# A second warm-up of TensorE, two matmul groups taken in turns, and another order of the loads, in one layer of a hybrid decoder

## The chip, the cores and the metric

The program runs on the 8 NeuronCores of one Trainium2 chip, two dies of four cores. Every core runs the same program on its own data; nothing passes between cores. A time is the device time of the slowest core in microseconds. Beside the runs there is one profiled execution of the program: its trace holds every instruction of each engine (TensorE, called PE in the rows, with PEld for its weight loads; VectorE, DVE; ScalarE, ACT; GpSimd, POOL; SyncE, SP, which here issues all loads) and every transfer. "us" are microseconds, and times of the trace count from the first instruction of the core.

## The reference

One layer of a decoder with two branches, for a prompt of 1024 tokens and for 8 samples of 8 new tokens each, all in float32:

```python
h = _rms_norm(x, attn_norm_g)
z = h @ w_in
q, k, v, a, g = jnp.split(z, [D_ATTN, 2 * D_ATTN, 3 * D_ATTN, 3 * D_ATTN + D_CONV], axis=-1)
q = _rms_norm(q.reshape(N, T, N_HEADS, HEAD_DIM), q_norm_g)
k = _rms_norm(k.reshape(N, T, N_HEADS, HEAD_DIM), k_norm_g)
attn, k_state, v_state = attend(q, k, v)
u = a * jax.nn.sigmoid(g)
c = _causal_depthwise(jnp.concatenate([conv_left, u], axis=1), conv_w, conv_b)
c = jax.nn.silu(_layer_norm(c, conv_ln_g, conv_ln_b))
x = x + jnp.concatenate([attn, c], axis=-1) @ w_out
h = _rms_norm(x, ffn_norm_g)
x = x + (jax.nn.silu(h @ w_gate) * (h @ w_up)) @ w_down
```

The model width is 1024, with 8 heads of 64, 512 convolution channels and a feed-forward width of 2816. `attend` is a dilated window attention over three patterns. The outputs are the layer's result, the keys and values, and the last 30 columns of u.

## The kernel before

Each core has 128 prompt tokens (every second one of a quarter) and one sample of 8 tokens. Its x has 712 columns: 418 of tokens that only serve as keys and values ("key half", columns 0 to OTH), and 294 (OTH to NCOL) for which the GLU is needed as well. x lies with the model width on the partitions, in KT = 8 tiles of 128. Weights come as a stream of pieces of 128x1024 float32 (512 KB), numbered in the order of use: 0 to 7 the GLU's a and gate columns (four channel groups c, two sides each), 8 to 11 the queries, 12 to 15 the values, 16 to 19 the keys, then the output projection and the feed-forward layer.

The GLU, value and key products are done in parts, for precision. ScalarE rounds a piece or a tile of x to a high part (`high`, L835; `xa_high`, L839, for the 294 columns; `xb_high`, L843, for the key half), and a second engine takes the remainder as low part (`low`, L1061 on VectorE, L456 on GpSimd for piece 0; `x_low`, L1066 on VectorE). TensorE then adds three products for each of the 8 tiles: high by high, high by x low, low by high. One GLU group (one piece) is thus 24 matmuls of 294 columns; each of its groups has a PSUM bank of its own.

All order is written out by hand: each engine runs one list of instructions, with semaphore counts that it waits for. SyncE issues the loads in the order of its list; an entry that must wait (a piece whose buffer is still read) holds up all behind it. Buffers for raw pieces are six (RAWS), so piece n waits for the low part of the piece six before it.

The start runs like this. TensorE multiplies a constant 13 times (L529, "warm-up"). Loads come in the order x tiles 0 and 1, piece 0, x tiles 2 to 7, pieces 1 to 4, two key loads of two tiles each, piece 5, two key loads, two small loads, pieces 6, 7 and 12, 13. Group 0 (L549) uses a tile of x as soon as it is cut, high by high first, the low part of the weights last; group 1 goes by parts. Groups 2 to 7 run through `mm3` (L513 to L515). In the middle of group 7, L560 to L564 take the column sums of the squares of x, as products with a constant matrix: they wait until all squares are added (`x_ac2` at 4) and until ScalarE has read the first four GLU banks (`ag_raw` at 4, `take_glu`, L881), as the sums use two of these banks.

Squares: ScalarE squares all 712 columns of each of the 8 tiles (`x_square`, L850). GpSimd adds the first four (L485), VectorE the last four and the two halves (`add_squares`, L1085, L1088). The mean square of the sums goes through a root on ScalarE (L890) and a reciprocal on VectorE (L1113) and scales the GLU (L1125 and following), the convolution and all that follows.

After the groups come the four query products (L518), two value tiles (L591 to L593, `vals`), the sums of the query squares (L731), six key tiles (`keys`) with their turns, and further value tiles, mixed with the attention's scores (L644), turns and sums. The layer norm of the convolution takes two column sums through TensorE (`ln_sums`, L706): the first for the mean, the second for the variance, which VectorE prepares at L1311. The value tile between them is split by x tiles around the second sum. The rest of the time, from the projection on, is the feed-forward layer (L518).

Of the kernel before, what the change touches and what calls it, by code (L numbers as in the profile page):

```python
# [88 lines left out]
def raw_slot(n):  # L89

    return SPLIT.index(n) % RAWS
# [8 lines left out]
LO_POOL = [0]  # L100
LO_DVE = [n for n in SPLIT if n not in LO_POOL]
# [8 lines left out]
def layer(nc, w_stream, xT, small_d, mats_d, stT, mask_p, mask_s, kT_c, v_c, cache_k, cache_v,  # L110
          yT_out, ko, vo, uo, so, nk_old, nv_old):
    with ExitStack() as ctx:
# [18 lines left out]
        def sem(name):  # L131
            return ctx.enter_context(nc.semaphore(name))
# [96 lines left out]
        w_hi, w_lod, w_lop, w_used = sem("w_hi"), sem("w_lo_by_vector"), sem("w_lo_by_pool"), sem("w_used")  # L229
# [24 lines left out]
        def lo_done(n):  # L254

            return (w_lop, LO_POOL.index(n) + 1) if n in LO_POOL else (w_lod, LO_DVE.index(n) + 1)

# [97 lines left out]
        def _(sp):  # L355
# [22 lines left out]
            def load_x(k, n, c0, c1, done):  # L378
                sp.dma_start(xr[:, k:k + n, c0:c1], xT[k:k + n, :, c0:c1].rearrange("k p n -> p k n")).then_inc(done, 16)  # L379
# [9 lines left out]
            for j in range(1, 4):  # L389
                load_x(2 * j, 2, OTH, NCOL, xa_in[j])  # L390
            for n in range(1, 4):
                piece(n)
            piece(4)
            load_x(0, 2, 0, OTH, xb_in[0])
            load_x(2, 2, 0, OTH, xb_in[1])
            piece(5)
            load_x(4, 2, 0, OTH, xb_in[2])
            load_x(6, 2, 0, OTH, xb_in[3])
            sp.dma_start(mats[:], mats_d).then_inc(mats_in, 16)
            sp.dma_start(ust[:, :, 0:PADC], stT).then_inc(st_in, 16)  # L400
            for n in (6, 7, N_V, N_V + 1):
                piece(n)
# [46 lines left out]
        def _(pool):  # L449
# [3 lines left out]
            def low(n):  # L453
                w = cut_piece(n)
                pool.wait_ge(w_hi, SPLIT.index(n) + 1)
                pool.tensor_tensor(w[:, 1, :], raw[:, raw_slot(n), :], w[:, 0, :].bitcast(F32),  # L456
                                   ALU.subtract).then_inc(w_lop, 1)

# [19 lines left out]

            low(0)

            for k in range(1, KT // 2):
                pool.wait_ge(x_sq, k + 1)
                if k >= 2:
                    pool.wait_ge(x_ac, k - 1)
                pool.tensor_tensor(acc[:], acc[:], xq[:, (k - 1) % 2], ALU.add).then_inc(x_ac, 1)  # L485
# [23 lines left out]
        def _(pe):  # L509
# [18 lines left out]
            for _ in range(13):  # L528
                pe.matmul(bank(7, P), ones_c[:], ones_c[:], start=True, stop=True)  # L529
# [6 lines left out]
            by_part = [(part, x_part, k) for part, x_part in ((0, 0), (0, 1), (1, 0)) for k in range(KT)]  # L536
            as_inputs_come = []
            for k in range(KT + 2):
                as_inputs_come += [(0, 0, k)] * (k < KT) + [(0, 1, k - 2)] * (k >= 2)
                as_inputs_come += [(1, 0, 2 * k - 12), (1, 0, 2 * k - 11)] * (k >= 6)  # L540
            for side, steps in enumerate((as_inputs_come, by_part)):
                n = N_AG + side
                pe.wait_ge(w_hi, n + 1)
                for i, (part, x_part, k) in enumerate(steps):
                    if (part, k) == (1, 0):
                        cut(n)
                    if side == 0 and part == 0:
                        pe.wait_ge((xa_hi, xa_lo)[x_part], k + 1)
                    last = pe.matmul(bank(n, NAG), w_part(n, part, k), x2[:, k, x_part, OTH:NCOL], start=(i == 0),  # L549
                                     stop=(i == len(steps) - 1))  # L550
                last.then_inc(w_used, 1)
# [195 lines left out]
            vals(4, range(4))  # L747
            pe.wait_ge(ln_cs, 2)
            ln_sums(7, ln_vv)
            vals(4, range(4, KT))  # L750
# [71 lines left out]
        def _(act):  # L822
# [36 lines left out]
            for k in range(2, KT):  # L859
                xa_high(k)  # L860
            for n in range(1, 5):
                high(n)
            for k in range(KT // 2):
                xb_high(k)
                x_square(k)
            high(5)
            x_square(4)
            x_square(5)
            high(6)
            x_square(6)  # L870
            x_square(7)
            high(7)
# [184 lines left out]
        def _(dve):  # L1057
            def low(n):
                w = cut_piece(n)
                dve.wait_ge(w_hi, SPLIT.index(n) + 1)  # L1060
                dve.tensor_tensor(w[:, 1, :], raw[:, raw_slot(n), :], w[:, 0, :].bitcast(F32),  # L1061
                                  ALU.subtract).then_inc(w_lod, 1)
# [11 lines left out]
            for n in range(1, 5):  # L1074
                low(n)
            for k in range(KT // 2):
                x_low(k, 0, OTH, xb_hi, xb_lo)

            def add_squares(i):

                if i:
                    dve.wait_ge(x_ac2, i)
                if i < KT // 2 - 1:
                    dve.wait_ge(x_sq, KT // 2 + 2 + i)
                    dve.tensor_tensor(acc2[:], acc2[:], xq2[:, i], ALU.add).then_inc(x_ac2, 1)  # L1085
                else:
                    dve.wait_ge(x_ac, KT // 2 - 1)
                    dve.tensor_tensor(acc[:], acc[:], acc2[:], ALU.add).then_inc(x_ac2, 1)  # L1088

            low(5)  # L1090
            add_squares(0)
            low(6)
            add_squares(1)
            add_squares(2)
            low(7)
            add_squares(3)
# [399 lines left out]
```

## Time and profile before

| | |
|---|---|
| runs | 285.21, 286.7 and 307.07 us, median 286.7 |
| profiled execution | 284.78 us |
| span of its slowest core, shown in the rows | 282.8 us (281.5 to 282.8 over the 8 cores) |
| TensorE busy | 274.2 us, 97% of the span |
| VectorE, ScalarE, GpSimd busy | 127.0, 110.9, 53.0 us |
| mean granted clock of TensorE | 0.988 on six of eight cores (one at 0.994) |
| chain that ended last | TensorE 87%, transfers 5%, VectorE 3%, SyncE's issuing 2%, ScalarE 2% |

The span is counted from the first to the last instruction of the program on the core; the execution's time has about 2 us around it. Busy time is no measure of what an engine decides: TensorE is busy in nearly every slice, so the places where it is idle, or busy at the lower granted clock, are what can be read as lost.

### The profile page before, as it was taken

Reading aid. Unit: us, or ns where it says so; the run is one execution under the profiler, and the core shown is the slowest. Engines: PE = TensorE matmul, PEld = TensorE weight load, DVE = VectorE, ACT = ScalarE, POOL = GpSimd, SP = SyncE. Lnnn points to the kernel's source line nnn. Section 1 sums busy time; section 2 is a strip of 40 time slices with the busy share of each in tenths; the row PEclk is TensorE's granted clock in tenths of the full one; section 3 lists DMA queues with packets and bytes.
Section 4 is the critical chain, followed back from the end, with each engine's and each line's share of the span. In section 5 each row is a group of like instructions: output and inputs, shape, how many; then the busy total and the mean of one; then the engine's idle time right before and its main releaser. Section 6 shows DMA issues by size and latency. Waiting matters only on the chain.

```text
span 282.8 us, 5200 instructions; the slowest of 8 cores (281.5 to 282.8 us)
## 1 busy us (share of the span) xinstructions
PE 274.2 (97%) x2068; PEld 250.4 (89%) x2068; DVE 127.0 (45%) x283; ACT 110.9 (39%) x240; POOL 53.0 (19%) x95
## 2 busy tenths in 40 slices
PE   6799899999999999899999999999999999999996
PEld 6699799888786876486899999999999999999996
DVE  1578968789999984747503131111111111000000
ACT  3759985496579543795705330000000000000000
POOL 0307021049478800000000021110111111000000
PEclk9599999999999999999999999999999999999999
DMA  7999994999998196006997999999999999860000
GB/s 157 299 317 322 320 318 156 265 323 336 158 176 163 45 283 203 0 0 121 300 334 140 260 333 333 338 341 291 304 279 269 309 264 290 289 172 20 12 10 20
DMA packets 22615, 62.70 MB, mean 222 GB/s; under 512 B 4152, under 2 KB 9016, under 8 KB 22464
## 3 DMA queue, kind: packets, MB, share of 16 engines
q1 hardware_dynamic: 22592, 62.38, 75.9%
q8 instruction: 16, 0.26, 0.4%
q14 instruction: 7, 0.06, 0.0%
HBM read 61.13 MB, written 5.44 MB: 235 GB/s over the span
## 4 chain that ended last, share of the span: by engine, by line
PE 87%; DMA 5%; DVE 3%; SPq 2%; ACT 2%; issue 0%
PE ps L518 51%; PE ps L591 8%; PE ps L593 8%; PE ps L592 8%; DMA xr<-in_xT 5%; PE ps L701 2%; PE ps L668 2%; PE ps L644 2%; DVE x L1066 1%; PE ps L513 1%; SPq L361 1%; PE ps L515 1%; PE ps L514 1%; DVE ring L1061 1%; PE ps L614 1%; SPq L379 1%
## 5 line engine op out<-in xcount | busy, mean ns | idle before, releaser
L518 PE MATMUL ps<-h,whole 128*128 128x136 f32 x512 | 60.0, 279 | 0.0
L518 PEld LDWEIGHTS ps<-h,whole 128*128 128x128 f32 x512 | 59.6, 190 | 0.0
L503 POOL TENSOR_TENSOR s<-sl,r 128x136 f32<-128x136 f32 x22 | 10.4, 473 | 128.9 <-ACT sl L1049 128.9
L1049 ACT ACTIVATE sl<-gt 128x136 f32<-128x136 f32 x22 | 7.0, 316 | 65.9 <-DVE gt L1365 65.8
L591 PE MATMUL ps<-ring,x 128*128 128x512 f32 (+1 forms) x72 | 29.0, 402 | 0.0
L592 PE MATMUL ps<-ring,x 128*128 128x512 f32 (+1 forms) x72 | 28.4, 395 | 0.0
L593 PE MATMUL ps<-ring,x 128*128 128x512 f32 (+1 forms) x72 | 28.4, 395 | 0.0
L518 PE MATMUL ps<-acts,whole 128*128 128x136 f32 x224 | 26.3, 279 | 0.0
L518 PEld LDWEIGHTS ps<-acts,whole 128*128 128x128 f32 x224 | 26.1, 190 | 0.0
L518 PE MATMUL ps<-h,raw 128*128 128x136 f32 x192 | 22.6, 279 | 0.0
L518 PEld LDWEIGHTS ps<-h,raw 128*128 128x128 f32 x192 | 22.4, 190 | 0.0
L1368 DVE TENSOR_TENSOR acts<-ps,s 128x136 f32<-128x136 f32 x22 | 6.6, 300 | 32.5 <-PE ps L518 29.5
L1371 DVE TENSOR_TENSOR y<-ps,y 128x136 f32<-128x136 f32 x8 | 2.4, 300 | 38.4 <-PE ps L518 38.4
L1365 DVE TENSOR_TENSOR gt<-ps,r 128x136 f32<-128x136 f32 x22 | 6.6, 299 | 29.1 <-PE ps L518 29.0
L1061 DVE TENSOR_TENSOR ring<-raw,ring 128x1024 fp32r<-128x1024 f32 x13 | 17.6, 1359 | 4.2 <-ACT ring L835 4.2
L473 POOL TENSOR_TENSOR cv<-cv,prod 128x128 f32<-128x128 f32 x30 | 15.2, 508 | 19.5 <-ACT prod L937 19.5
L937 ACT ACTIVATE prod<-u,small 128x128 f32<-128x128 f32 x58 | 18.4, 390 | 0.0
L473 POOL TENSOR_TENSOR cvo<-cvo,prod 128x128 f32<-128x128 f32 x28 | 17.0, 607 | 5.3 <-ACT prod L937 5.3
L593 PEld LDWEIGHTS ps<-ring,x 128*128 128x128 f32 (+1 forms) x72 | 13.0, 180 | 3.7
L592 PEld LDWEIGHTS ps<-ring,x 128*128 128x128 f32 (+1 forms) x72 | 13.0, 180 | 3.4
L591 PEld LDWEIGHTS ps<-ring,x 128*128 128x128 f32 (+1 forms) x72 | 13.0, 180 | 3.4
L835 ACT ACTIVATE ring<-raw 128x1024 fp32r<-128x1024 f32 x14 | 14.6, 1053 | 3.2 <-DMA raw<-in_w_stream 3.2
(175 smaller groups left out, 465.6 us busy)
## 6 DMA issues: line engine op xcount, KB each, us to landing
whole<-in_w_stream SPq DMA_DIRECT2D x52, 512.0 KB, 8.2
raw<-in_w_stream SPq DMA_DIRECT2D x42, 512.0 KB, 8.3
out_nk_old<-in_cache_k SPq DMA_DIRECT2D x4, 512.0 KB, 16.4
out_nv_old<-in_cache_v SPq DMA_DIRECT2D x4, 512.0 KB, 19.2
xr<-in_xT SPq DMA_DIRECT2D x4, 418.0 KB, 14.1
ckT<-in_kT_c SPq DMA_DIRECT2D x1, 1536.0 KB, 12.7
cvv<-in_v_c SPq DMA_DIRECT2D x1, 1536.0 KB, 10.0
xr<-in_xT SPq DMA_DIRECT2D x4, 294.0 KB, 7.1
```

The source lines that it names most:

```text
L473: pool.tensor_tensor(dst, dst, prod[:, i % PRODS, :], ALU.add).then_inc(cp_a, 1)
L503: pool.tensor_tensor(s2[:, f % 2, :], sl[:, f % 2, :], r2[:], ALU.mult).then_inc(g_s2, 1)
L518: return pe.matmul(bank(b, NTOK), whole_slot(n)[:, k * P:(k + 1) * P], x, start=first, stop=last)
L591: pe.matmul(out[0:w], h, wh, start=(k == 0), stop=False)
L592: pe.matmul(out[0:w], h, wl, start=False, stop=False)
L593: last = pe.matmul(out[0:w], l, wh, start=False, stop=(k == KT - 1))
L835: act.activation(cut_piece(n)[:, 0, :], raw[:, raw_slot(n), :], ACT.Copy).then_inc(w_hi, 1)
L937: act.activation(dst if j == 1 else prod[:, i % PRODS, :], src, ACT.Copy, scale=w).then_inc(cp_p, 1)
L1049: act.activation(sl[:, f % 2, :], gt[:, f % 2, :], ACT.Silu).then_inc(g_si, 1)
L1061: dve.tensor_tensor(w[:, 1, :], raw[:, raw_slot(n), :], w[:, 0, :].bitcast(F32), ALU.subtract).then_inc(w_lod, 1)
L1365: dve.tensor_tensor(gt[:, i, :], bank(gate_bank(f), NTOK), r2[:], ALU.mult).then_inc(g_t, 1)
L1368: dve.tensor_tensor(acts[:, f, :], bank(up_bank(f), NTOK), s2[:, i, :], ALU.mult).then_inc(g_av, 1)
```

## The change

TensorE gets seven more warm-up products after the first two x tiles are cut. Piece 1 is loaded ahead of x tiles 4 to 7, and cut (high and low) in between them. Groups 0 and 1 are computed in turns, by two or four x tiles each (`first_pieces`). The low part of piece 0 and the adding of the first four squares go from GpSimd to VectorE, which now adds all squares. The four key loads go in turns with pieces 5, 6 and 7, ahead of the two small loads, and ScalarE's and VectorE's lists for squares, key tiles and pieces 5 to 7 are put in that order. In the attention, the value tile with number 4 is no longer split around the variance sum.

```diff
--- before.py
+++ after.py
@@ -97,8 +97,6 @@
 NWHOLE = len(WHOLE)
 
 
-LO_POOL = [0]
-LO_DVE = [n for n in SPLIT if n not in LO_POOL]
 DVE_CT = 2
 
 PRODS = 12
@@ -226,7 +224,7 @@
         xa_in, xb_in = [sem(f"xa_in{j}") for j in range(4)], [sem(f"xb_in{j}") for j in range(4)]
         raw_in = [sem(f"raw_in{r}") for r in range(RAWS)]
         whole_in = [sem(f"whole_in{r}") for r in range(2 * RING)]
-        w_hi, w_lod, w_lop, w_used = sem("w_hi"), sem("w_lo_by_vector"), sem("w_lo_by_pool"), sem("w_used")
+        w_hi, w_lo, w_used = sem("w_hi"), sem("w_lo"), sem("w_used")
         mem_s = sem("memsets")
         t_in = sem("table_in")
         xa_hi, xa_lo, xb_hi, xb_lo, x_sc, x_sq, x_ac, x_ac2, x_ss, x_ms, x_cs, x_ek, x_rt, x_rs, x_rc = (sem(f"x_{n}") for n in (
@@ -253,7 +251,7 @@
 
         def lo_done(n):
 
-            return (w_lop, LO_POOL.index(n) + 1) if n in LO_POOL else (w_lod, LO_DVE.index(n) + 1)
+            return w_lo, SPLIT.index(n) + 1
 
         def cut_piece(n):
             slot = ring_slot(n)[0]
@@ -386,19 +384,19 @@
             sp.dma_start(small[:], small_d).then_inc(small_in, 16)
             load_x(0, 2, OTH, NCOL, xa_in[0])
             piece(0)
-            for j in range(1, 4):
+            load_x(2, 2, OTH, NCOL, xa_in[1])
+            piece(1)
+            for j in range(2, 4):
                 load_x(2 * j, 2, OTH, NCOL, xa_in[j])
-            for n in range(1, 4):
+            for n in range(2, 5):
                 piece(n)
-            piece(4)
-            load_x(0, 2, 0, OTH, xb_in[0])
-            load_x(2, 2, 0, OTH, xb_in[1])
-            piece(5)
-            load_x(4, 2, 0, OTH, xb_in[2])
-            load_x(6, 2, 0, OTH, xb_in[3])
+            for j in range(4):
+                load_x(2 * j, 2, 0, OTH, xb_in[j])
+                if j < 3:
+                    piece(5 + j)
             sp.dma_start(mats[:], mats_d).then_inc(mats_in, 16)
             sp.dma_start(ust[:, :, 0:PADC], stT).then_inc(st_in, 16)
-            for n in (6, 7, N_V, N_V + 1):
+            for n in (N_V, N_V + 1):
                 piece(n)
             for n in (N_Q, N_Q + 1):
                 whole_piece(n)
@@ -450,12 +448,6 @@
             pool.memset(ones_c[:], 1.0 / DC).then_inc(mem_s, 1)
             pool.memset(neg_half, -0.5).then_inc(mem_s, 1)
 
-            def low(n):
-                w = cut_piece(n)
-                pool.wait_ge(w_hi, SPLIT.index(n) + 1)
-                pool.tensor_tensor(w[:, 1, :], raw[:, raw_slot(n), :], w[:, 0, :].bitcast(F32),
-                                   ALU.subtract).then_inc(w_lop, 1)
-
             taps_done = 0
 
             def taps(count):
@@ -476,14 +468,6 @@
                         pool.tensor_tensor(cv[:, c, TS:NTOK], cv[:, c, TS:NTOK], cvo[:, c, :], ALU.add).then_inc(cp_m, 1)
                     taps_done += 1
 
-            low(0)
-
-            for k in range(1, KT // 2):
-                pool.wait_ge(x_sq, k + 1)
-                if k >= 2:
-                    pool.wait_ge(x_ac, k - 1)
-                pool.tensor_tensor(acc[:], acc[:], xq[:, (k - 1) % 2], ALU.add).then_inc(x_ac, 1)
-
             pool.wait_ge(x_ac2, KT // 2)
             pool.memset(qb[:], 0.0).then_inc(q_z, 1)
 
@@ -525,30 +509,44 @@
 
 
             pe.wait_ge(mem_s, 1)
-            for _ in range(13):
-                pe.matmul(bank(7, P), ones_c[:], ones_c[:], start=True, stop=True)
+            def warm(count):
+                for _ in range(count):
+                    pe.matmul(bank(7, P), ones_c[:], ones_c[:], start=True, stop=True)
+
+            warm(13)
+            pe.wait_ge(xa_hi, 2)
+            warm(7)
 
             def glu(c, side, k):
                 n = N_AG + 2 * c + side
                 return mm3(bank(n, NAG), n, k, x2[:, k, :, OTH:NCOL], k == 0, k == KT - 1)
 
 
-            by_part = [(part, x_part, k) for part, x_part in ((0, 0), (0, 1), (1, 0)) for k in range(KT)]
-            as_inputs_come = []
-            for k in range(KT + 2):
-                as_inputs_come += [(0, 0, k)] * (k < KT) + [(0, 1, k - 2)] * (k >= 2)
-                as_inputs_come += [(1, 0, 2 * k - 12), (1, 0, 2 * k - 11)] * (k >= 6)
-            for side, steps in enumerate((as_inputs_come, by_part)):
-                n = N_AG + side
-                pe.wait_ge(w_hi, n + 1)
-                for i, (part, x_part, k) in enumerate(steps):
-                    if (part, k) == (1, 0):
-                        cut(n)
-                    if side == 0 and part == 0:
+            def first_pieces(n, ks, part):
+
+                for k in ks:
+                    for x_part in range(2 - part):
                         pe.wait_ge((xa_hi, xa_lo)[x_part], k + 1)
-                    last = pe.matmul(bank(n, NAG), w_part(n, part, k), x2[:, k, x_part, OTH:NCOL], start=(i == 0),
-                                     stop=(i == len(steps) - 1))
-                last.then_inc(w_used, 1)
+                        last = pe.matmul(bank(n, NAG), w_part(n, part, k), x2[:, k, x_part, OTH:NCOL],
+                                         start=(k == 0 and part == 0 and x_part == 0),
+                                         stop=(k == KT - 1 and part == 1))
+                return last
+
+            pe.wait_ge(w_hi, 1)
+            first_pieces(0, (0, 1), 0)
+            first_pieces(0, (2, 3), 0)
+            cut(0)
+            first_pieces(0, (0, 1, 2, 3), 1)
+            pe.wait_ge(w_hi, 2)
+            first_pieces(1, (0, 1, 2, 3), 0)
+            first_pieces(0, (4, 5), 0)
+            first_pieces(0, (4, 5), 1)
+            first_pieces(1, (4, 5), 0)
+            cut(1)
+            first_pieces(1, (0, 1, 2, 3, 4, 5), 1)
+            for n in range(2):
+                first_pieces(n, (6, 7), 0)
+                first_pieces(n, (6, 7), 1).then_inc(w_used, 1)
             for c in range(1, CT):
                 for side in range(2):
                     cut(2 * c + side)
@@ -744,10 +742,9 @@
             pe.wait_ge(v_ev, 4)
             ln_sums(7, ln_mm)
             turn_sample_probs()
-            vals(4, range(4))
+            vals(4)
             pe.wait_ge(ln_cs, 2)
             ln_sums(7, ln_vv)
-            vals(4, range(4, KT))
             scores(2)
             turn_probs(1)
             pe.wait_ge(ln_v, 1)
@@ -856,20 +853,28 @@
             xa_high(0)
             xa_high(1)
             high(0)
-            for k in range(2, KT):
+            xa_high(2)
+            xa_high(3)
+            high(1)
+            for k in range(4, KT):
                 xa_high(k)
-            for n in range(1, 5):
+            for n in range(2, 5):
                 high(n)
-            for k in range(KT // 2):
-                xb_high(k)
-                x_square(k)
+            x_square(0)
+            x_square(1)
             high(5)
+            xb_high(0)
+            x_square(2)
+            x_square(3)
+            high(6)
+            xb_high(1)
             x_square(4)
             x_square(5)
-            high(6)
+            high(7)
             x_square(6)
             x_square(7)
-            high(7)
+            xb_high(2)
+            xb_high(3)
 
             for k in range(KT):
                 act.activation(xs[:, k, :], xr[:, k, S_AT:NCOL], ACT.Copy, scale=g1s[:, k:k + 1]).then_inc(x_sc, 1)
@@ -1059,7 +1064,7 @@
                 w = cut_piece(n)
                 dve.wait_ge(w_hi, SPLIT.index(n) + 1)
                 dve.tensor_tensor(w[:, 1, :], raw[:, raw_slot(n), :], w[:, 0, :].bitcast(F32),
-                                  ALU.subtract).then_inc(w_lod, 1)
+                                  ALU.subtract).then_inc(w_lo, 1)
 
             def x_low(k, c0, c1, cut_, done):
                 dve.wait_ge(cut_, k + 1)
@@ -1071,29 +1076,40 @@
             dve.tensor_scalar(qg8, qgs, -DH ** -0.5, None, ALU.mult).then_inc(q_g, 1)
             for k in range(KT):
                 x_low(k, OTH, NCOL, xa_hi, xa_lo)
-            for n in range(1, 5):
+                if k in (1, 5):
+                    low(k // 4)
+            for n in range(2, 5):
                 low(n)
-            for k in range(KT // 2):
-                x_low(k, 0, OTH, xb_hi, xb_lo)
-
-            def add_squares(i):
-
-                if i:
-                    dve.wait_ge(x_ac2, i)
-                if i < KT // 2 - 1:
-                    dve.wait_ge(x_sq, KT // 2 + 2 + i)
-                    dve.tensor_tensor(acc2[:], acc2[:], xq2[:, i], ALU.add).then_inc(x_ac2, 1)
-                else:
-                    dve.wait_ge(x_ac, KT // 2 - 1)
-                    dve.tensor_tensor(acc[:], acc[:], acc2[:], ALU.add).then_inc(x_ac2, 1)
-
+
+            def add_first_squares(k):
+
+                dve.wait_ge(x_sq, k + 1)
+                if k >= 2:
+                    dve.wait_ge(x_ac, k - 1)
+                dve.tensor_tensor(acc[:], acc[:], xq[:, (k - 1) % 2], ALU.add).then_inc(x_ac, 1)
+
+            def add_last_squares(k):
+                dve.wait_ge(x_sq, k + 1)
+                if k >= 6:
+                    dve.wait_ge(x_ac2, k - 5)
+                dve.tensor_tensor(acc2[:], acc2[:], xq2[:, k - 5], ALU.add).then_inc(x_ac2, 1)
+
+            add_first_squares(1)
             low(5)
-            add_squares(0)
+            x_low(0, 0, OTH, xb_hi, xb_lo)
+            add_first_squares(2)
+            add_first_squares(3)
             low(6)
-            add_squares(1)
-            add_squares(2)
+            x_low(1, 0, OTH, xb_hi, xb_lo)
+            add_last_squares(5)
             low(7)
-            add_squares(3)
+            add_last_squares(6)
+            add_last_squares(7)
+            dve.wait_ge(x_ac, 3)
+            dve.wait_ge(x_ac2, 3)
+            dve.tensor_tensor(acc[:], acc[:], acc2[:], ALU.add).then_inc(x_ac2, 1)
+            x_low(2, 0, OTH, xb_hi, xb_lo)
+            x_low(3, 0, OTH, xb_hi, xb_lo)
             for k in range(KT // 2, KT):
                 x_low(k, 0, OTH, xb_hi, xb_lo)
 
```

## Rows read from the trace of the kernel before

**Rows 1.** Waits of TensorE after 31 us: who waited for whom, us in total, times, longest.

```profile
PE ps L706 <- DVE lr L1311: 0.9, 1, 0.9
```

**Rows 2.** Three windows: length, busy us (instructions) of each engine, granted clock, transfer share, GB/s.

```profile
5.71:8.52 2.81, 0.01 (x2) 0.00 (x1) 0.96 (x2) 1.92 (x3) 0.00 (x0) 0.85 0.89 239
11.20:14.40 3.20, 3.19 (x12) 2.80 (x12) 2.54 (x7) 2.03 (x3) 0.00 (x0) 0.50 1.00 305
18.58:28.35 9.77, 9.77 (x74) 9.69 (x72) 7.76 (x7) 7.89 (x13) 5.16 (x3) 1.00 1.00 319
```

**Rows 3.** Timeline of TensorE: start, us, engine, line, operation, count [idle before].

```profile
0.99 4.72 PE L529 MATMUL ps<-ones_c 128*128 128x128 f32 x26 [0.99 <-POOL cols L451]
...
29.86 0.41 PE L513 MATMUL ps<-x,ring 128*128 128x294 f32 x1 [1.35 <-DVE ring L1061]
...
38.13 0.41 PE L560 MATMUL ps<-acc,ones_c 128*128 128x148 f32 x2
...
48.83 0.48 PE L591 MATMUL ps<-ring,x 128*128 128x512 f32 x1
...
60.09 1.08 PE L731 MATMUL ps<-qsq,mats 128*128 128x272 f32 x4
...
116.12 0.50 PE L706 MATMUL ps<-lr,ones_c 128*128 128x136 f32 x2 [0.86 <-DVE lr L1311]
```

**Rows 4.** Timeline of ScalarE from 7 to 41 us.

```profile
7.41 1.06 ACT L835 ACTIVATE ring<-raw 128x1024 fp32r<-128x1024 f32 x1 [0.84 <-DMA raw<-in_w_stream]
9.02 2.02 ACT L839 ACTIVATE x<-xr,small 128x294 fp32r<-128x294 f32 x4 [0.55 <-DMA xr<-in_xT]
...
12.98 1.06 ACT L835 ACTIVATE ring<-raw 128x1024 fp32r<-128x1024 f32 x1 [0.25 <-DMA raw<-in_w_stream]
14.86 1.06 ACT L835 ACTIVATE ring<-raw 128x1024 fp32r<-128x1024 f32 x1 [0.82 <-DMA raw<-in_w_stream]
...
20.26 0.64 ACT L843 ACTIVATE x<-xr,small 128x418 fp32r<-128x418 f32 x1 [1.39 <-DMA xr<-in_xT]
20.81 0.78 ACT L850 ACTIVATE acc<-xr 128x712 f32<-128x712 f32 x1
...
31.48 2.49 ACT L875 ACTIVATE xs<-xr,small 128x136 f32<-128x136 f32 x8
33.87 0.40 ACT L881 ACTIVATE ta<-ps 128x294 f32<-128x294 f32 x1
...
40.53 0.45 ACT L890 ACTIVATE rroot<-rr 128x294 f32<-128x294 f32 x1 [0.38 <-DVE rr L1102]
```

**Rows 5.** Timelines of VectorE, and of GpSimd (one row, its three adds).

```profile
9.59 3.82 DVE L1066 SCALAR_TENSOR_TENSOR x<-xr,small,x 128x294 fp32r<-128x294 f32 x6 [2.46 <-ACT x L839]
14.07 1.23 DVE L1061 TENSOR_TENSOR ring<-raw,ring 128x1024 fp32r<-128x1024 f32 x1 [0.66 <-ACT ring L835]
...
27.06 2.75 DVE L1061 TENSOR_TENSOR ring<-raw,ring 128x1024 fp32r<-128x1024 f32 x1
29.73 0.89 DVE L1085 TENSOR_TENSOR acc<-acc,xq 128x712 f32<-128x712 f32 x1
...
41.94 1.98 DVE L1113 RECIPROCAL rstd<-rroot 128x294 f32<-128x294 f32 x1
...
62.60 1.49 DVE L1061 TENSOR_TENSOR ring<-raw,ring 128x1024 fp32r<-128x1024 f32 x1 [0.76 <-ACT ring L835]
...
120.84 0.90 DVE L1278 CUSTOM_DVE_ANT_0 probs<-ps,mkp 128x712 f32<-128x712 f32 x1 [1.03 <-PE ps L644]
...
22.90 5.82 POOL L485 TENSOR_TENSOR acc<-acc,xq 128x712 f32<-128x712 f32 x3 [11.99 <-ACT xq L850]
```

**Rows 6.** Loads issued: names, queue, count, KB each, median us to landing.

```profile
raw<-in_w_stream SPq DMA_DIRECT2D x42, 512.0 KB, 8.3
...
xr<-in_xT SPq DMA_DIRECT2D x4, 418.0 KB, 14.1
...
xr<-in_xT SPq DMA_DIRECT2D x4, 294.0 KB, 7.1
```

## The prediction

> **What bounds the kernel now.** I first asked the list of waits who keeps TensorE idle. After 31 us there is one line, 0.9 us [rows 1]; the rest is back-to-back matmuls, so a part moved on another engine is worth only what it takes from TensorE's own line. The other losses lie before 31 us, so the windows came next [rows 2]. In 5.71 to 8.52 TensorE has nothing to do and the granted clock falls; 11.20 to 14.40 is dense at the lower level (1.2 GHz), 12 matmuls of 294 columns in 3.20 us, 0.267 each; 18.58 to 28.35 is dense at the upper level (2.4 GHz), 72 in 9.77 us, 0.136 each. In TensorE's timeline [rows 3] the reader is to see the 1.35 us stall at 29.86, the sums of squares at 38.13, the values' start at 48.83, and the restart at 116.12 after 0.86 idle. From 48.83 to the span's end at 282.8 only that wait remains. The gain is what the first 48.83 us give, plus what becomes of 0.86. The timelines of ScalarE, VectorE and GpSimd [rows 4, 5] and the sizes of the loads [rows 6] say how early TensorE can be fed.
>
> **First two groups.** Gone are the waits in by-part order; added are 7 warm-ups, and 48 matmuls stay 48. ScalarE has the first x half cut at 6.57 (0.84 before the row at 7.41) and piece 0's high part at 8.47 [rows 4]. The 13 warm-ups are 26 records in 4.72 us [rows 3], 0.36 us each over both clock levels; the later 7 thus take at most 2.5 us, and some 1.3 if all ran at the upper level. They start at 6.57 and end between 7.9 and 9.1. What they can cost is small: 4 matmuls (0.54) follow, and the next x tile is not cut before 9.55. I take zero, upper end 0.1.
>
> Piece 1 moves ahead of x tiles 4 to 7. From 9.02 to 12.98 two x loads of 294 KB and one piece of 512 KB landed [rows 4, 6], 278 KB/us, so piece 1 lands at 9.02+512/278 = 10.9, the next x load at 11.9, the last at 13.0. ScalarE: tiles 2 and 3 to 10.05, piece 1 to 12.0, tiles 4 and 5 to 13.0, 6 and 7 to 14.0. VectorE takes over the low part of piece 0 from GpSimd, 1.23 by its own rows [rows 5], to 9.7, then low parts of x at no more than 3.82/6 = 0.64: tiles 2 and 3 to 11.0, tile 5 at 13.7, piece 1 to 14.95, tiles 6 and 7 to 16.2. TensorE at 0.136 follows: group 0's tiles 2 and 3 to 11.1, its low parts to 11.7, group 1 from 12.0 to 13.1, tiles 4 and 5 to 14.6, group 1's low parts 14.95 to 15.8, tile 7 from 16.2, end at 17.3. Piece 2 lands as before, same bytes ahead of it; high part to 15.92, low part from 16.2 to 17.45 [rows 4, 5]. The third group starts at **17.45**, against 18.58 now.
>
> The clock is the unknown. If it falls once more and is down from 11 to 14.5, as the second window shows it [rows 2], 9 instead of 16 matmuls fit in 12.0 to 14.5 and the rest packs densely behind: 14.5+27x0.136 = 18.2, a loss of 0.75. The lower end is nothing lost, the upper is rival (b). The trace's nearest rows are an idle of 2.81 before a fall [rows 2], and a stall of 1.35 at 29.86 without one (1.00 in the window that ends with it). The longest new wait is 0.5, nearer to the second; I take the upper level and keep 18.2 for the range.
>
> **The stall at 29.86.** VectorE's low part of piece 5 took 2.75 there against 1.23 elsewhere, beside GpSimd's adds [rows 5]. The order of key half and pieces changes too: 319 GB/s [rows 2] are 311 KB/us, and after the first key load lands at 20.26, piece 5 comes at 21.9, then key load, piece 6 at 24.9, key load, piece 7 at 27.9, last key load at 29.2 (418 and 512 KB in turn [rows 6]). ScalarE squares at 0.78 and cuts a key tile at 0.55 to 0.64 [rows 4]: piece 5's high part ends at 22.95, 6's at 25.9, 7's at 28.95. VectorE's low parts end at 24.2, 27.9 and 30.3, with three adds more for it at 0.89. TensorE wants them at 17.45+3x3.26 = 27.2, 30.5 and 33.7: 3 us in hand each. The stall goes. SP's queue now holds the last key load, the two small loads and all later pieces behind piece 7, which waits for piece 1's low part (14.95); by then loads up to 26.2 are in flight, so this costs nothing; with that cover gone it would delay the last key load by as much as the wait.
>
> **What is late next: the sums of squares.** TensorE would reach them at 17.45+132x0.136 = 35.4. They wait for acc (VectorE: last add and join at about 33) and for ScalarE to have taken four GLU banks. ScalarE: last squares to 30.7, two key tiles to 31.9, the scaled x 2.4 (31.48 to 33.87 [rows 4]) to 34.3, four banks at 0.3 (a row of 0.40, overlapped) to 35.5. So the sums start at **35.5** for 38.13: 2.6 us earlier; with the clock fallen once, 36.2, 1.9 earlier.
>
> **What of it passes on.** Behind the sums ScalarE is not earlier: its chain to the root of the mean square had only 0.38 idle [rows 4] and starts 0.4 later, so the root stays at 40.5. VectorE's reciprocal waited for piece 12's low part until 41.94 [rows 5]; that part is now done ahead of it, so the reciprocal comes at 41.0, 0.95 earlier, and the gates, sigmoids and low parts behind it too. The tightest meeting is key piece 19: low part done at 62.60+1.49 = 64.1, and TensorE takes it 18 matmuls after its query sums at 60.09, at 60.09+1.08+18x0.235 = 65.4 (0.235 is (60.09-48.83)/48 [rows 3]). 1.3 of slack and 0.95 allow TensorE 2.2 in all. Between 1.9 and 2.2 (0 below, if ScalarE is 2.6 later than worked out) I take **2.1**.
>
> **The wait at 116.** All of the fifth value tile now runs before the variance sum, which covers the 0.86 [rows 1, 3]: 0.9 with the refill. The sum itself comes 12x0.235-0.9 = 1.9 later; VectorE has 1.03 idle before the next masked scores [rows 5], so 0.9 is left, and TensorE has the 24 matmuls of the last value tile (5.6) before it needs those scores. I take **0.9**; ends 0 and 0.9.
>
> Removed at nothing: GpSimd's adds (its next duty waits for the join anyway). VectorE's adds: covered by the 3 us above.
>
> **Sum.** 2.1+0.9 = 3.0 off the profiled execution's 284.78 (span 282.8 and 2.0 around it): 281.8. That execution stands 0.4 below the lowest run shown (285.21) and 1.9 below the median (286.7); a timed run lies a little above it, so I add 0.8, nearer the lower: **282.6 us**.
>
> **Rivals.** (a) *ScalarE becomes the bound.* If the last key load lands 1.5 us late (pieces are now between the key loads), the sums come at 37.0: 1.1+0.9 gained, 283.6. For: every engine on this chain is full from 20 on. Against: the bytes ahead of it are counted, only 1024 KB more than before. 0.17.
>
> (b) *The clock stays down: slower.* If the three waits inside the two groups bring it to 1.2 GHz and hold it there, 48x0.267 = 12.8 us from 8.52 end at 21.3, and the sums come at 21.3+17.9 = 39.2, 1.1 late; less 0.9, the span is 0.2 longer: 285.8. It decides once the groups end after 18.58+1.35+0.9 = 20.8. For: the fall at 5.71 to 8.52. Against: the waits are a fifth of that, and once TensorE is at half speed it has no more waits. 0.07.
> The Trainium skill, TensorE: Matmul & The Clock Gate, HAM oscillation, speaks for (b): short bursts of matmuls with waits for data between them drop the clock again and again, so that each burst starts cold; by that rule the time would be (b)'s. The trace has only the 1.35 stall to set against it, after which the clock held.
>
> (c) *The later variance sum is paid for:* VectorE's 0.9 reaches TensorE, or ScalarE's sqrt and its next table load collide with the exponentials. 0.9 not gained: 283.5. 0.12. Against it stand 5.6 us of cover.
>
> (d) *More:* the 2.6 of the sums pass on whole, VectorE being faster throughout without GpSimd's adds beside it: 3.5 off, 282.1. 0.06.
>
> The forecast has 0.58. **Range** 280.8 to 286.0: from (d) less 1.3 (the two lower runs shown are 1.5 apart) to (b). Within 2% (5.7 us, about what a measurement of this kernel tells from no change): the first two groups lose 18.58-8.52-48x0.136 = 3.5, the stall 1.35, the late wait 0.9, 5.8 in all, and all of it would have to come back; no case reaches that or its opposite: faster 0.04, same 0.94, slower 0.02.
>
> **What would show it.** Third group starting near 17.5; granted clock 1.00 from about 4 us on; no wait before 29.86's group; a short wait of the sums for ScalarE near 35.5; the root still at 40.5; no wait at 116. Wrong if the clock is 0.50 while the second group runs, if the sums come later than 36.5, or if a new TensorE wait stands between 45 and 66 or 118 and 135.

## The result and the profile after

The changed kernel runs in 282.71 us (median) against 286.69 us, a ratio of 0.9873 with a 95% interval of 0.9834 to 0.9912; a second measurement on another chip gave 0.9896 (0.9875 to 0.9917). By the ratios that is 3.0 to 3.6 us less; 282.6 and 3.0 had been forecast. Some executions of several versions were disturbed: the two medians count them, the ratios and all comparisons leave them out, and the traces quoted are undisturbed, except those of the warm-up alone, where undisturbed cores, or stretches ahead of the disturbance, are read.

The profiled execution took 283.05 us, its cores 279.4 to 281.3 us. Its slowest core, 3, is the one shown. First TensorE's waits over the whole span, which answer [rows 1] (who waited for whom, us in total, times, longest):

```profile
PE ps L530 <- ACT x L836: 1.2, 1, 1.2
PE ps L514 <- POOL cols L449: 1.0, 1, 1.0
PE ps L530 <- ACT ring L832: 0.9, 1, 0.9
PE ps L530 <- DVE x L1071: 0.2, 1, 0.2
```

The wait of 0.86 for the variance (L706 in [rows 1]) is gone, and so is the 1.35 at 29.86 [rows 3]; what is left belongs to the start (L514 the warm-ups, L530 the first two groups). TensorE's timeline on this core, as in [rows 3]:

```profile
0.99 7.28 PE L514 MATMUL ps<-ones_c 128*128 128x128 f32 x40 [0.99 <-POOL cols L449]
8.38 0.80 PE L530 MATMUL ps<-x,ring 128*128 128x294 f32 x4
10.37 0.40 PE L530 MATMUL ps<-x,ring 128*128 128x294 f32 x1 [1.18 <-ACT x L836]
10.93 1.37 PE L530 MATMUL ps<-x,ring 128*128 128x294 f32 x7 [0.16 <-DVE x L1071]
13.20 6.69 PE L530 MATMUL ps<-x,ring 128*128 128x294 f32 x36 [0.90 <-ACT ring L832]
19.73 0.30 PE L497 MATMUL ps<-x,ring 128*128 128x294 f32 x1
...
37.63 0.41 PE L558 MATMUL ps<-acc,ones_c 128*128 128x148 f32 x2
...
48.33 0.48 PE L589 MATMUL ps<-ring,x 128*128 128x512 f32 x1
```

The warm-ups now run through to the first group on this core: no idle of 2.81 as in [rows 2] (on five other cores the second warm-up waits 0.38 to 1.47 for the x tiles). But two waits are 1.18 and 0.90, and 36 matmuls from 13.20 on take 6.69 us, 0.186 each where 0.136 is the pace of the upper clock. The windows (length, busy us and instructions of each engine, granted clock, transfer share, GB/s) say why, on this core and on core 0 of the same execution:

```profile
core 0: us, PE busy (x) PEld busy (x) DVE busy (x) ACT busy (x) POOL busy (x), PEclk, DMA share, GB/s
...
13.00:17.00 4.00, 4.00 (x29) 3.90 (x30) 3.54 (x6) 2.87 (x6) 0.00 (x0) 1.00 1.03 335
...
core 3: us, PE busy (x) PEld busy (x) DVE busy (x) ACT busy (x) POOL busy (x), PEclk, DMA share, GB/s
8.00:13.00 5.00, 2.85 (x15) 1.84 (x13) 2.18 (x3) 2.21 (x4) 0.00 (x0) 1.00 1.00 275
13.00:17.00 4.00, 3.80 (x16) 3.80 (x17) 3.38 (x6) 2.94 (x6) 0.00 (x0) 0.57 0.98 311
```

On cores 1 and 3 the clock fell after these waits; on the other six it stayed at 1.00 from the first warm-up on. In the kernel before it had fallen on all eight (mean granted clock 0.988 on seven of them, 0.994 on core 2). ScalarE and VectorE on core 3:

```profile
9.78 0.97 ACT L836 ACTIVATE x<-xr,small 128x294 fp32r<-128x294 f32 x2 [1.45 <-DMA xr<-in_xT]
12.09 1.06 ACT L832 ACTIVATE ring<-raw 128x1024 fp32r<-128x1024 f32 x1 [1.34 <-DMA raw<-in_w_stream]
...
34.49 0.39 ACT L886 ACTIVATE ta<-ps 128x294 f32<-128x294 f32 x1
...
40.77 0.45 ACT L895 ACTIVATE rroot<-rr 128x294 f32<-128x294 f32 x1
```

```profile
22.63 1.23 DVE L1066 TENSOR_TENSOR ring<-raw,ring 128x1024 fp32r<-128x1024 f32 x1
...
41.44 1.98 DVE L1129 RECIPROCAL rstd<-rroot 128x294 f32<-128x294 f32 x1
```

Piece 1 lands at 12.09 where 10.9 was worked out (its cut starts at 11.4 in the mean of the cores), the root is at 40.77 for 40.53 before, and piece 5's low part takes 1.23 and is done at 23.9, not 29.8.

Milestones, as means over the eight cores of a profiled execution:

| | third group | sums of squares | values | end |
|---|---|---|---|---|
| before | 19.04 | 37.51 | 48.21 | 282.19 |
| after | 18.32 | 36.37 | 47.15 | 280.29 |
| after, second measurement | 17.81 | 35.95 | 46.86 | 279.85 |

From the sample scores (L633 before) to the end both executions of the changed kernel take 176.28 us, the kernel before 177.41: 1.13 is the part in the attention, the rest lies ahead of the values. By these traces the whole change is worth 1.9 and 2.3 us in the mean of the cores, less than the timed runs show.

Three of the runs below start with the same code (value tile split again, piece 19 first, banks first). Their means are 17.30, 17.80 and 17.70 for the third group and 35.27, 35.79 and 35.66 for the sums, so the start scatters by up to 1 us between executions of the same code.

### The profile page after: what moved, and what is told of

Same layout as the page of the kernel before. It is cut to its first block, busy times and chain, and to the rows that moved or that the text cites. A ratio compares the mean times of both kernels' runs of the same rounds, so it can differ in the third digit from the quotient of the medians.

```text
span 281.3 us, 5231 instructions; the slowest of 8 cores (279.4 to 281.3 us)
## 1 busy us (share of the span) xinstructions
PE 275.5 (98%) x2082; PEld 252.7 (90%) x2082; DVE 125.6 (45%) x287; ACT 110.6 (39%) x240; POOL 45.7 (16%) x91
## 4 chain that ended last, share of the span: by engine, by line
PE 94%; DMA 3%; SPq 1%; ACT 0%; issue 0%; DVE 0%
PE ps L502 52%; PE ps L589 8%; PE ps L591 8%; PE ps L590 8%; DMA raw<-in_w_stream 3%; PE ps L530 2%; PE ps L497 2%; PE ps L498 2%; PE ps L499 2%; PE ps L699 2%; PE ps L666 2%; PE ps L642 2%; PE ps L612 1%; PE ps L678 1%; PE ps L631 1%; PE ps L562 0%
## 5 line engine op out<-in xcount | busy, mean ns | idle before, releaser
L1384 DVE TENSOR_TENSOR acts<-ps,s 128x136 f32<-128x136 f32 x22 | 6.6, 300 | 32.5 <-PE ps L502 29.5
L465 POOL TENSOR_TENSOR cv<-cv,prod 128x128 f32<-128x128 f32 x30 | 17.3, 576 | 19.1 <-ACT prod L942 19.1
L1066 DVE TENSOR_TENSOR ring<-raw,ring 128x1024 fp32r<-128x1024 f32 x14 | 17.3, 1241 | 5.6 <-ACT ring L832 5.4
L465 POOL TENSOR_TENSOR cvo<-cvo,prod 128x128 f32<-128x128 f32 x28 | 15.6, 558 | 5.1 <-ACT prod L942 5.1
## 6 DMA issues: line engine op xcount, KB each, us to landing
cvv<-in_v_c SPq DMA_DIRECT2D x1, 1536.0 KB, 11.1
```

Of the source, the lines that this page charges most:

```text
L465: pool.tensor_tensor(dst, dst, prod[:, i % PRODS, :], ALU.add).then_inc(cp_a, 1)
L1384: dve.tensor_tensor(acts[:, f, :], bank(up_bank(f), NTOK), s2[:, i, :], ALU.mult).then_inc(g_av, 1)
```

## The experiments

Besides its ratio, each kernel is read by the mean span of all cores in all its compared runs, which scatters less than the slowest core. It was 282.4 to 282.5 for the kernel before and 279.42 for the changed kernel, measured beside the runs on the key order, the turns and piece 19 below. In the first measurement of the changed kernel it was 280.10.

**The changed kernel without the second warm-up.**

```diff
-            pe.wait_ge(xa_hi, 2)
-            warm(7)
```

> The changed kernel without the seven later warm-up matmuls. Theory: they keep TensorE at the upper clock through the first two groups. Without them the clock is at 0.50 for 3.4 to 6.8 us on most cores while these groups run, the third group starts some 0.8 us later in the mean of the cores (18.3 in the changed kernel), the sums of squares too, and the span is 0.5 to 0.8 us longer. Rival: the first two groups wait for x and piece 1 anyway, so a slow clock fills waits: third group and span within 0.3 us of the changed kernel.

Ratio 0.9911 (0.9883 to 0.9938), mean core 280.09. The windows of its slowest core show the clock down again while the groups run:

```profile
8.00:13.00 5.00, 3.72 (x14) 3.17 (x15) 2.10 (x3) 3.42 (x5) 0.00 (x0) 0.67 0.95 283
13.00:17.00 4.00, 4.00 (x20) 4.00 (x19) 3.84 (x6) 3.04 (x6) 0.00 (x0) 0.56 1.00 343
```

The third group starts at 18.74 in the mean, 0.4 to 0.9 later than in the two executions of the changed kernel. The granted clock falls to 0.50 on all eight cores, for 3.4 to 6.8 us each. The warm-up is worth about 0.7 us of mean core span here, by means across two chips; on the chip of this run the kernel of the next experiment, less the 1.1 that its split costs, gives the same (280.09 against 280.44-1.1 = 279.3). But beside the 280.10 of the first measurement nothing would be left, and the intervals of the ratios overlap. The sign is that of the theory, the rival's zero is not excluded by the timing alone.

**The changed kernel with the value tile split again, and the kernel before with it unsplit.**

```diff
-            vals(4)
+            vals(4, range(4))
             pe.wait_ge(ln_cs, 2)
             ln_sums(7, ln_vv)
+            vals(4, range(4, KT))
```

This is the first edit; the second is its reverse, on the kernel before.

> The changed kernel with the fifth value tile split again around the variance sum. Theory: the wait of 0.86 before the variance sum comes back whole, about 1.1 us with the refill, and nothing else moves: span 1.0 to 1.2 longer, sums of squares and sample scores where they are in the changed kernel. Rival: the later variance sum costs elsewhere in the attention, so that the split is worth nothing either way: span within 0.3.

> The kernel before with the unsplit fifth value tile alone. Theory: 1.0 to 1.2 us shorter, all of it after 112 us, no new wait of TensorE between 118 and 135. Rival: on the slower start of this kernel VectorE's masked scores come too late and give 0.3 or more back: under 0.8 shorter.

Split again: ratio 0.9926 (0.9903 to 0.9949), mean core 280.44, 1.0 longer, across two chips. The wait is back, in TensorE's waits:

```profile
PE ps L704 <- DVE lr L1328: 0.9, 1, 0.9
```

Unsplit alone: 0.9957 (0.9936 to 0.9979), mean core 281.33 for 282.48, 1.15 shorter, with no wait of TensorE after 31 us on the core shown. The milestones say it without the scatter of the start: scores to end 177.37 and 176.29. In the kernel split again the sums and the sample scores are not where the changed kernel has them, as was expected, but 0.7 to 1.3 us earlier (35.27 and 102.69); that is the scatter of the start. The gain is 1.1, whole, on both kernels; rival (c) of the prediction is refuted.

**The kernel before with the second warm-up alone**, run twice.

```diff
             for _ in range(13):
                 pe.matmul(bank(7, P), ones_c[:], ones_c[:], start=True, stop=True)
+            pe.wait_ge(xa_hi, 2)
+            for _ in range(7):
+                pe.matmul(bank(7, P), ones_c[:], ones_c[:], start=True, stop=True)
```

> The kernel before with the second warm-up alone. Theory: at the upper clock the two groups end about 1.5 us earlier (third group at some 17.5 for 19.0 in the mean), but the wait for piece 5's low part near 29.8 grows by nearly as much, so that the sums of squares start at most 0.5 earlier in the mean of the cores and the span is 0.2 to 0.5 shorter: the warm-up pays only with the other order behind it. Rival: the clock was all that cost, and 1.2 us or more reach the span.

> The kernel before with the second warm-up alone, once more. Theory: third group near 17.9 in the mean of the cores for 19.0, but TensorE then waits 1.3 to 2.0 us for piece 5's low part near 29.5 on nearly every core, so that the sums of squares start where they did (37.5) and the span is within 0.3 of before. Rival: 1.0 us or more reach the span.

The second measurement gave 1.0045 (1.0019 to 1.0071): slower by a little, clear of the noise but far within 2%. The first gives no ratio. The expected shift of the wait is there, and more than it. Core 1 of the first execution, waits and then windows:

```profile
PE ps L513 <- DVE ring L1064: 2.0, 1, 2.0
```

```profile
18.50:28.00 9.50, 9.50 (x72) 9.39 (x70) 7.61 (x7) 8.40 (x12) 4.49 (x3) 1.00 0.98 327
30.20:33.60 3.40, 3.40 (x16) 3.40 (x17) 3.37 (x4) 3.40 (x9) 0.00 (x0) 0.59 1.01 322
```

The third group starts at 18.20 on this core, TensorE is 2.03 us idle up to 30.17, and then the clock is down: the sums start at 39.92, 2.4 later than the mean before. On core 0 of the same execution the wait was 1.66 and the clock stayed at 1.00; its sums start at 37.42. In the second measurement's trace cores 6 and 7, with waits of 1.95 and 1.77, lost the clock as well. So the earlier start bought nothing, because piece 5's low part was not earlier, and where the clock fell behind the longer wait it cost a second time. Mean core 282.53 against 282.37; the slowest core is 1.3 us longer in the mean.

**The kernel before with the key order alone** (key loads in turns with pieces 5 to 7, all squares added by VectorE, piece 0's low part on VectorE). The core of the edit, on SyncE's list:

```diff
-            piece(4)
-            load_x(0, 2, 0, OTH, xb_in[0])
-            load_x(2, 2, 0, OTH, xb_in[1])
-            piece(5)
-            load_x(4, 2, 0, OTH, xb_in[2])
-            load_x(6, 2, 0, OTH, xb_in[3])
+            for j in range(4):
+                load_x(2 * j, 2, 0, OTH, xb_in[j])
+                if j < 3:
+                    piece(5 + j)
```

> The kernel before with the second half of the change alone: key loads in turns with pieces 5 to 7, all squares added by VectorE, and piece 0's low part on VectorE; no second warm-up, no turns, the fifth value tile split. Theory: this is what takes the wait near 29.5 away (0.4 in the mean of the cores, 1.35 on the worst), so that the sums of squares come 0.4 earlier than before in the mean with the third group starting where it was (19.0), and the span is 0.4 shorter; it makes room for an earlier third group. Rival: the squares on VectorE and the later last key load cost as much as the wait: span within 0.2 of before or longer.

Ratio 0.9969 (0.9950 to 0.9987), mean core 281.43 for 282.44: 1.0 shorter in this mean, 0.6 by the milestone of the values (47.59). The third group is where it was (18.99), the sums at 36.89 for 37.51, and no core waits near 29.5. More than the 0.4 expected, and of the theory's sign. The run changes the order of the loads and the engine of the adds together. Piece 5's high part starts at 21.3 instead of 24.7 in the mean, and its low part takes 1.23 instead of 2.75. Either might have been enough: on core 5 of the kernel before, a low part of 1.23 behind the high part's end at 26.41 would, by estimate, have been done at 27.6, ahead of TensorE at 28.51. Which of the two was needed is not shown.

**The changed kernel without the turns.**

```diff
-            load_x(2, 2, OTH, NCOL, xa_in[1])
-            piece(1)
-            for j in range(2, 4):
+            for j in range(1, 4):
                 load_x(2 * j, 2, OTH, NCOL, xa_in[j])
-            for n in range(2, 5):
+            for n in range(1, 5):
                 piece(n)
```

with the first two groups in the order of the kernel before, and ScalarE's and VectorE's lists to match.

> The changed kernel with the first two groups and the first loads as before (x ahead of piece 1, group 0 as tiles come, group 1 by parts); second warm-up, key order and the unsplit value tile stay. Theory of the prediction: the turns let TensorE work while x and piece 1 arrive, and without them the third group starts about 1 us later than in the changed kernel and the span is 0.5 to 1.0 longer. Rival: what TensorE does between the arrivals is the same either way; with the upper clock the old order gives the third group at some 17.6 to 18.0 (as in the run of the second warm-up alone), and the span is the same or up to 0.4 shorter.

> The changed kernel itself once more, for a comparison on the same chip as the three others. Expected: 0.98 to 0.992 of the kernel before, third group at 17.3 to 18.4 in the mean of the cores.

Without the turns 0.9907 (0.9891 to 0.9924), beside them 0.9896 (0.9875 to 0.9917); mean core 279.57 and 279.42; third group at 17.91 and 17.81. The rival held: the old order is as good within 0.15 us, at much the same clock (during the first groups it fell on cores 4 and 5 here, on cores 2 and 4 in the execution beside it). Moving piece 1 ahead of two x loads brings it 588/278 = 2.1 us sooner, by the rate of [rows 4, 6], but leaves 12 more matmuls (1.6 us) for after its arrival.

One core of the changed kernel's second execution shows rival (a) of the prediction in the small. Core 1, waits and windows:

```profile
PE ps L558 <- ACT tg L886: 0.9, 1, 0.9
```

```profile
35.00:36.50 1.50, 0.59 (x6) 0.38 (x4) 0.43 (x1) 1.50 (x6) 0.00 (x0) 1.00 1.02 320
...
38.00:40.00 2.00, 2.00 (x13) 2.00 (x13) 1.97 (x9) 2.00 (x4) 0.02 (x1) 0.58 1.02 348
40.00:42.00 2.00, 2.00 (x11) 2.00 (x11) 1.46 (x4) 1.97 (x5) 1.70 (x2) 0.56 1.00 348
```

The sums waited 0.9 for ScalarE's GLU banks, as ScalarE had itself been idle 1.75 us for piece 5's load and cut it from 23.14 on (21.97 in the mean). The clock fell behind the sums, and the values began at 48.81 where the other seven cores have 45.8 to 47.8; with 281.6 it was that execution's slowest core.

**Three tries behind the sums.** Key piece 19 cut earlier; then with ScalarE reading the four GLU banks right after its last squares; then both without the turns.

```diff
             high(18)
-            prods(8)
             high(19)
-            prods(4)
+            prods(12)
...
             for n in range(16, 20):
                 low(n)
-                taps(2)
+            taps(8)
...
             x_square(6)
             x_square(7)
+            take_glu(0)
+            take_glu(1)
```

> The changed kernel with key piece 19 cut earlier: its high part ahead of ScalarE's 8 products of the convolution, the low parts 16 to 19 ahead of VectorE's taps between them. Theory: TensorE's wait of about 0.2 near 63.5 on the cores that started early is gone, and from the query sums to the sample scores the mean is 45.3 us, as before, instead of 45.6; span 0.2 to 0.3 shorter in the mean of the cores, nothing on the slowest. Rival: the convolution, which is then later, brings the wait back at another place in the key stage or at the mean's sum: no change or longer.

> The changed kernel with key piece 19 cut earlier, as in the run before, and with ScalarE reading the first four GLU banks right after its last squares, ahead of the scaled x and of two key tiles. Theory: where the changed kernel's sums of squares waited, ScalarE was the cause; now no core waits at the sums (0.2 to 0.9 on two to three cores of eight) and no core loses the upper clock near 38; the slowest core is 0.5 to 1.0 shorter in such an execution, the mean 0.1 to 0.3. Rival: the scaled x and the key tiles are then late for the queries and values, and a wait of 0.3 or more appears at 38 to 48.

> The same two moves on the kernel without the turns: first two groups and first loads as before, second warm-up, key order, unsplit value tile. Theory: the turns add nothing once the clock is up, so this stands within 0.2 per cent of the run with the turns, third group 17.6 to 18.1 in the mean. Rival: the turns hide late loads on single cores, and without them the slowest core is 0.5 us or more longer.

Piece 19 first: 0.9889 (0.9874 to 0.9905). The wait near 63.5 is gone on every core; from the query sums to the sample scores the mean is 45.4 us, for 45.5 and 45.6 in the changed kernel and 45.3 before: 0.05 to 0.2 gained there, not the 0.3 expected, the mean core is 279.36 beside 279.42, and one core now waits 0.17 near 94. Banks first: 0.9876 (0.9849 to 0.9903); no core waits at the sums, none loses the clock there; but the 0.1 to 0.3 expected in the mean did not come (279.44), nor the 0.5 to 1.0 on the slowest core. One core of that execution shows an idle of 1.33 at 137.8 for which the profile names no releaser; that stays open. Without the turns: 0.9907 (0.9888 to 0.9927), third group at 18.13, mean core 279.72, the clock down on three cores where the run with the turns has one. That is 0.31% behind the run with the turns, more than the 0.2 of the theory, and 0.5 us on the slowest core, as the rival had it; the two intervals overlap. None of the three stands apart from the changed kernel's 0.9873 and 0.9896, so none is called better.

## Why the prediction was right, point by point, and where its steps missed

**The sum: right, in part by luck.** 3.0 off was forecast, 3.0 and 3.6 were measured; 282.6 lies beside 282.71. But the profiled execution was forecast at 281.8 and took 283.05, 1.7 less than before and not 3.0. And 0.8 was added because a timed run lies a little above the profiled one; the other runs compared took 281.98 to 282.37, below it. These two errors offset each other. The parts that gave the sum are other than forecast, too. Of the prediction's own signs of being wrong three showed on some cores of the first execution: the clock at 0.50 while the second group runs (cores 1 and 3), sums later than 36.5 (36.97 and 37.63 on these two), and a new TensorE wait between 45 and 66 (0.19 to 0.25 at 63.4 to 64.0 on four cores).

**First two groups: missed.** The third group was put at 17.45; it came at 18.32 and 17.81 in the mean, at 17.30 to 17.80 in the three other executions with this start, and at 19.73 on the profiled core. Two terms were mis-sized. One is the x load ahead of piece 1: its cut was taken to start at 9.02, as on one core before (9.06 in the mean there), and starts at 9.60 and 9.56 in the mean. Piece 1 follows it by 1.81 and 1.56, about as worked out (1.84), and is so at 11.4 and 11.1 for 10.9; core 3, 0.76 late with the x load and with 2.31 to piece 1 (12.09-9.78), is the worst of the eight. In the three other executions the x load is cut from 9.25 to 9.40 on and piece 1 from 10.8, as forecast, so this term moves with the loads from one execution to the next. The other is the clock: in the first execution the six cores that kept it have the third group at 17.96 in the mean, the two that lost it at 19.06 and 19.73. The step also credited the turns with what the clock does. It never priced the old order at the upper clock: by its own rows that is 12.98+1.06+24x0.136 = 17.3, as early as the new one. The runs without the turns show it about as early, at 17.91 and 18.13.

**The clock: half right.** It held on six cores of eight, on five in the second execution. "The longest new wait is 0.5" was wrong: 1.18 and 0.90 on core 3. There it fell, for a loss of 36x(0.186-0.136) = 1.8, where 0.75 was allowed. Rival (b), the clock down throughout, did not come about. The rule set beside it, in the Trainium skill, TensorE: Matmul & The Clock Gate, HAM oscillation, that waits between bursts bring the array back to the lower clock, agrees with cores 1 and 3 and with the warm-up alone (clock 0.59 behind a wait of 2.0); core 0 there, with a wait of 1.66 and the clock at 1.00, is the other side. The window cited against (b) ends where the stall of 1.35 begins; the trace does have 1.00 behind that stall, from 29.86 to 36.

**The stall at 29.86: right, its price that of one core.** Piece 5's low part ended at 23.86 on the profiled core for 24.2 forecast, and took 1.23. Its removal is worth 0.6 to 1.0 by itself, about half of the start's gain, and without it the earlier start is worth nothing, as the warm-up alone shows. The 1.35 was the longest of the eight cores before; three had no such wait, and the mean was 0.40.

**The sums: mechanism right, size missed.** 35.5 was forecast; the means are 36.37 and 35.95 (35.27 to 35.79 in the three other executions), 37.63 on the profiled core, because the third group was late. The 2.6 gained was counted from 38.13, the latest of the eight cores; in the mean of 37.51 there was less to gain, and 1.1 and 1.6 came. On the cores that were early the wait for ScalarE is there (0.17 and 0.55 on two, 0.3 and 0.9 on two of the second execution), so the order of what comes late next was read correctly. Rival (a), which put 1.0 on it, was too low for the one core that had it worst: the wait cost 0.9 and the clock behind it 1.6 (12.32 from the sums to the values, 10.7 on the other cores).

**What passes on: right in place, size missed.** On core 3 the root is at 40.77 (40.5 forecast) and the reciprocal at 41.44 for 41.0. In the mean the reciprocal is 0.05 and 0.54 earlier than before (41.27 and 40.78 for 41.32), not 0.95. TensorE's new wait is at key piece 19, 0.2 on four cores and on one of the second execution; its price is small, as the run with that piece cut first shows. The term of 2.1 came out at 0.8 and 1.2 by the start of the sample scores (104.78 before, 104.01 and 103.58), and at 2.1, 1.6 and 1.7 in the three other executions.

**The wait at 116: under-sized.** 0.9 was taken, 1.1 came, on two kernels. From its first matmul to the scores behind it the tile with the sum takes 5.98 us on the core shown, for 7.06 before; of the difference of 1.08 the wait is 0.86, the rest the restart of the matmuls on both sides of the small product, and the upper end of 0.9 left that out.

So the parts are 1.1 from the value tile, 0.6 to 1.0 from the key order with the adds, 0.7 to 0.8 from the second warm-up once that order is there (279.57 without the turns, against 281.43-1.1 = 280.3 without warm-up and turns, if the 1.1 carries over), and 0.15 to 0.3 from the turns, which is within the scatter.

## What to carry to other kernels

A step that starts an engine earlier is worth what the next input is earlier, and no more; find that input first, as here piece 5's low part, and mend it before or with the step. A wait on TensorE has two prices, its length and the lower clock that may follow, so an earlier start that only makes a later wait longer can end slower. A forecast for all cores is better summed from the mean of their traces: the core shown of the kernel before was the latest of eight at the sums, and its stall of 1.35 was 0.40 in the mean. Where work is fed by one stream of loads, compare an interleaved order with the old one at the same clock before crediting the order.

## What the runs showed of the hardware that was not expected

The same seven matmuls gave about 0.7 us in one kernel and cost 0.45% (0.19 to 0.71%) of the slowest core's time in another, 0.16 us in the mean of the cores. The two kernels differ by the rest of the change; what the traces show between them is the long wait near 30 us. After waits of 1.35, 1.49 and 1.66 us in dense work the granted clock stayed at 1.00, after 1.77, 1.95 and 2.03 it fell; but after 1.92 it held as well (core 2 of the first execution of the warm-up alone: 24 matmuls in the 3.00 us from 30.50 on, at 1.00), so the length of one wait alone does not tell. After 0.9 ahead of the sums, twelve records of which have one column each, it fell too on one core.
